# Streaming encoder layer on 8 cores: another order of the plan's steps, and the spatial mix's bias added by VectorE in PSUM

### What does this kernel compute?

```python
def gmlp_spatial(v, w_s, b_s):
    ...
    w = jnp.where(mask[None], w_s[:, :lc, :lc], 0).astype(v.dtype)
    mixed = jnp.einsum('gts,bnsgd->bntgd', w, vs) + b_s[:, :lc].T[None, None, :, :, None]
    return mixed.reshape(bsz, L, GMLP_WIDTH)

def hybrid_layer(...):
    ...
    h = rms_norm(x, g_pre) * (1 + scale[:, None]) + shift[:, None]
    z, xbc, dt_raw, u, v, gt = jnp.split(h @ w_in, [i1, i2, i3, i4, i5], axis=-1)
    xbc, conv_new = causal_conv(xbc, conv_prev, conv_w, conv_b)
    ...
    y, ssm_new = ssd_scan(xs, dt, a, bm, cm, ssm_prev)
    ssd_out = (y + d_skip[:, None] * xs).reshape(bsz, L, SSD_WIDTH) * jax.nn.silu(z)
    v_n = layer_norm(v, g_v, beta_v)
    gmlp_out = jax.nn.silu(gt) * u * gmlp_spatial(v_n, w_s, b_s)
    mix = jnp.concatenate([ssd_out, gmlp_out], axis=-1) @ w_out
    out = x + gate[:, None] * rms_norm(mix, g_post)
```

### What does the change do?

The entries of the plan stand in another order in both parts. `mx` no longer starts each half of psQ with a matmul of the identity and the bias tile Rhl: its eight matmuls each start their own region. `me` has a new first instruction, which adds Rhl to psQ in place on VectorE, and then, after a wait on a new semaphore, the multiplication as before. The waits for Rhl's two sources are repeated on VectorE.

```diff
--- before.py
+++ after.py
@@ -77,34 +77,34 @@
         full = 0 <= m < n
         mn = m_ok(m + 1)
         mp1 = 0 <= m - 1 < n
+        add(scan, "tf", fp, 0)
+        add(ct(0), "xb", g, ct(0, 1))
         add(scan, "hd", fp)
-        add(scan, "tf", fp, 0)
         add(scan, "xd", fp, 0)
+        add(ct(0), "xa", g, ct(0, 1))
+        add(mp1, "mx", m - 1, 1)
+        add(ml, "ge", m, 0)
+        add(scan, "xd", fp, 1)
+        add(ct(0), "tp", g, ct(0, 1))
+        add(mp1, "me", m - 1, 1)
+        add(scan, "tf", fp, 1)
         add(cv, "hc", g)
-        add(ct(0), "xb", g, ct(0, 1))
-        add(ct(0), "xa", g, ct(0, 1))
-        add(scan, "tf", fp, 1)
-        add(scan, "xd", fp, 1)
         add(ml, "g", m, 0)
-        add(ct(0), "tp", g, ct(0, 1))
-        add(ml, "ge", m, 0)
-        add(mp1, "mx", m - 1, 1)
-        add(mp1, "me", m - 1, 1)
         add(scan, "tb", fp)
         add(scan, "bt", fp)
         add(f_ok(fn), "sq", "F", fn)
+        add(f_ok(fn), "rv", "F", fn)
         add(ml, "v", m, 0)
-        add(f_ok(fn), "rv", "F", fn)
         add(ct(0), "sl", g, ct(0, 1))
         add(ml, "u", m, 0)
         add(ml, "vs", m, 0)
         add(ml, "ue", m, 0)
+        add(ct(1), "xa", g, ct(1, 1))
         add(scan, "ms", fp)
+        add(ml, "vn", m, 0)
+        add(ct(1), "xb", g, ct(1, 1))
+        add(scan, "hu", fp)
         add(f_ok(fn), "xs", "F", fn)
-        add(ct(1), "xb", g, ct(1, 1))
-        add(ct(1), "xa", g, ct(1, 1))
-        add(ml, "vn", m, 0)
-        add(scan, "hu", fp)
         add(conv or ml, "dt", k)
         add(conv or ml, "dq", k)
         add(ml, "g", m, 1)
@@ -113,49 +113,49 @@
         add(conv or ml, "dp", k)
         add(k == GATE_AT(n), "gt", 0)
         add(ct(2), "xb", g, ct(2, 1))
+        add(conv or ml, "cu", k)
         add(ct(2), "xa", g, ct(2, 1))
-        add(conv or ml, "cu", k)
         add(conv or ml, "ce", k)
         add(f_ok(fn), "tr", "F", fn, 0)
-        add(f_ok(fn), "ev", "F", fn, 0)
         add(ml, "u", m, 1)
         add(ml, "ue", m, 1)
+        add(f_ok(fn), "ev", "F", fn, 0)
         add(ct(2), "tp", g, ct(2, 1))
         add(ct(1), "sl", g, ct(1, 1))
+        add(k < 2, "ws", k, 0)
         add(f_ok(fn), "tr", "F", fn, 1)
+        add(mn, "sq", "M", m + 1)
         add(f_ok(fn), "ev", "F", fn, 1)
-        add(k < 2, "ws", k, 0)
-        add(mn, "sq", "M", m + 1)
+        add(mn, "rv", "M", m + 1)
+        add(full, "v", m, 1)
+        add(ct(2), "sl", g, ct(2, 1))
+        add(ct(3), "xa", g, ct(3, 1))
+        add(ct(3), "xb", g, ct(3, 1))
+        add(ml, "g", m, 2)
+        add(full, "vs", m, 1)
         add(k < 2, "ws", k, 1)
-        add(full, "v", m, 1)
-        add(mn, "rv", "M", m + 1)
-        add(ct(2), "sl", g, ct(2, 1))
-        add(ct(3), "xb", g, ct(3, 1))
-        add(ct(3), "xa", g, ct(3, 1))
-        add(full, "vs", m, 1)
         add(mn, "xs", "M", m + 1)
-        add(ml, "g", m, 2)
+        add(mn, "tr", "M", m + 1, 0)
         add(ml, "ge", m, 2)
         add(ct(3), "tp", g, ct(3, 1))
-        add(full, "vn", m, 1)
-        add(mn, "tr", "M", m + 1, 0)
+        add(ml, "ue", m, 2)
         add(mn, "ev", "M", m + 1, 0)
         add(ml, "u", m, 2)
-        add(ml, "ue", m, 2)
         add(k < 2, "ws", k, 2)
         add(ct(4), "xb", g, ct(4, 1))
+        add(full, "vn", m, 1)
         add(ct(4), "xa", g, ct(4, 1))
         add(ct(3), "sl", g, ct(3, 1))
-        add(ml, "g", m, 3)
         add(ml, "ge", m, 3)
         add(ct(4), "tp", g, ct(4, 1))
+        add(ml, "g", m, 3)
         add(mn, "tr", "M", m + 1, 1)
         add(mn, "ev", "M", m + 1, 1)
-        add(ml, "mx", m, 0)
+        add(ml, "ue", m, 3)
+        add(ml, "me", m, 0)
         add(ml, "u", m, 3)
         add(ct(4), "sl", g, ct(4, 1))
-        add(ml, "ue", m, 3)
-        add(ml, "me", m, 0)
+        add(ml, "mx", m, 0)
         if first:
             add(True, "xb", g, 5)
             add(True, "xa", g, 5)
@@ -223,32 +223,32 @@
             s_ = 0 <= a < n or (a == n and j == 0)
             o_ = 0 <= c < n or (c == n and t == 0)
             p = 3 * j
+            conv(p, "tp")
+            add(s_, "hd", a, j)
+            sconv(*((0, 1) if j == 0 else ()))
+            add(s_, "lx", a, j)
+            add(s_, "tb", a, j)
+            add(s_, "bt", a, j)
             conv(p, "xb", "xa")
             add(o_, "o", c, t, 0)
-            sconv(*((0, 1) if j == 0 else ()))
-            conv(p, "tp")
-            add(s_, "hd", a, j)
             add(s_, "tx", a, j)
-            add(s_, "lx", a, j)
+            conv(p, "sl")
             add(o_, "o", c, t, 1)
             sconv(*((2, 3) if j == 0 else ()))
+            add(s_, "em", a, j, 0)
+            add(s_, "mc", a, j)
+            add(j == 1 and i < n, "hc", n + i + 1)
             conv(p + 1, "xb", "xa")
-            conv(p, "sl")
-            add(s_, "mz", a, j)
-            add(s_, "tb", a, j)
-            add(s_, "bt", a, j)
             add(s_, "cb", a, j)
-            add(s_, "mc", a, j)
+            add(o_, "o", c, t, 2)
             conv(p + 1, "tp")
-            add(o_, "o", c, t, 2)
             sconv(*((4, 5) if j == 0 else ()))
             add(i == n and j == 0, "sl", 2 * n, 5)
-            add(s_, "zs", a, j)
+            add(s_, "mz", a, j)
             add(s_, "sg", a, j, 0)
             add(s_, "ew", a, j, 0)
-            add(s_, "em", a, j, 0)
-            add(j == 1 and i < n, "hc", n + i + 1)
             add(i == n and j == 0, "shd")
+            add(s_, "zs", a, j)
             add(o_, "o", c, t, 3)
             add(s_, "ms", a, j)
             add(s_, "sg", a, j, 1)
@@ -256,26 +256,26 @@
             add(s_, "em", a, j, 1)
             add(s_, "hu", a, j)
             add(o_, "oe", c, t)
-            add(zv and j == 0, "gl", i)
-            add(i == 1 and j == 0, "gg")
 
             nxt = (a, 1) if (j == 0 and a < n) else (a + 1, 0)
             add(s_ and a < n, "m2", *nxt)
+            conv(p + 1, "sl")
+            add(i == 1 and j == 0, "gg")
+            conv(p + 2, "tp")
+            add(s_, "ye", a, j, 0)
+            zs_ = (2 * j, 2 * j + 1) if i < n else (0, 1, 2, 3) if (i == n and j == 0) else (None, None)
             conv(p + 2, "xb", "xa")
-            conv(p + 1, "sl")
-            conv(p + 2, "tp")
-            zs_ = (2 * j, 2 * j + 1) if i < n else (0, 1, 2, 3) if (i == n and j == 0) else (None, None)
             add(zv and zs_[0] is not None, "z", i, zs_[0])
             add(zv and zs_[0] is not None, "ze", i, zs_[0])
+            add(zv and j == 0, "gl", i)
             add(s_, "ym", a, j, 0)
-            add(s_, "ye", a, j, 0)
             for z_ in zs_[1:]:
                 add(zv and z_ is not None, "z", i, z_)
                 add(zv and z_ is not None, "ze", i, z_)
+
+            add(s_, "ye", a, j, 1)
             add(s_, "ym", a, j, 1)
-            add(s_, "ye", a, j, 1)
             conv(p + 2, "sl")
-
         add(i < n, "hl", i + 1)
         add(i == 1, "gl", 0)
         half(0, b, 1)
@@ -511,6 +511,7 @@
         d_wx = [d_wx, sem("d_wx1"), sem("d_wx2")]
         d_x = [sem("d_x0"), sem("d_x1")]
         d_hM, d_gc, d_wss = [sem("d_hM0"), sem("d_hM1")], [sem("d_gc0"), sem("d_gc1")], sem("d_wss")
+        bias_sum = sem("bias_sum")
         d_seg, d_gvs, d_bvs, d_vns = (sem(x) for x in ("d_seg", "d_gvs", "d_bvs", "d_vns"))
         d_hl, d_gl, d_g5, d_sc = [sem("d_hl0"), sem("d_hl1")], [sem("d_gl0"), sem("d_gl1")], sem("d_g5"), sem("d_sc")
         d_res, d_y = [sem("d_res0"), sem("d_res1")], [sem("d_y0"), sem("d_y1")]
@@ -1077,13 +1078,10 @@
                         e.wait_ge(d_wss, 32)
                     e.wait_ge(vg_full, N["vn"][("vn", s, j)])
                     for hf in range(2):
-                        e.matmul(psQ[:, hf * 512:(hf + 1) * 512], lhsT=identB,
-                                 rhs=(Rhl_s if s == n else Rhl)[:, 4 * hf:4 * hf + 4, :],
-                                 start=True, stop=False)
                         for q in range(4):
                             gr = 4 * hf + q
                             r = e.matmul(psQ[:, gr * 128:(gr + 1) * 128], lhsT=vhat[j][:, gr * 128:(gr + 1) * 128],
-                                         rhs=(WsT_s if s == n else WsT)[:, gr, :], start=False, stop=(q == 3))
+                                         rhs=(WsT_s if s == n else WsT)[:, gr, :], start=True, stop=True)
                         r.then_inc(q_full, 1)
                 elif kind == "mz":
                     _, s, j = step
@@ -1564,7 +1562,14 @@
                     js = slice(j * 128, (j + 1) * 128)
                     b_, n_ = g_use[("u", s, 3)]
                     e.wait_ge(g_free[b_], n_)
+                    if s == 0 and j == 0:
+                        e.wait_ge(o_free, o_use[("ws", 1, 2)])
+                    if s == n:
+                        e.wait_ge(d_wss, 32)
                     e.wait_ge(q_full, q_full_at(("mx", s, j)))
+                    psq = psQ[:].rearrange("p (g t) -> p g t", g=8)
```

(2 more changed lines are left out.)

### What did one profiled run look like?

One profiled execution on the slowest core, in us unless ns is written; L12 is line 12 of the kernel. 1 busy time (PEld: TensorE's weight loads), 2 busy tenths in 40 slices (PEclk: granted clock), 3 DMA queues, 4 the chain that ended last, 5 costly groups with the idle time before them and its releaser, 6 DMA issues.

```text
span 1602.4 us, 34306 instructions; the slowest of 8 cores (1596.4 to 1602.4 us)
## 1 busy us (share of the span) xinstructions
PE 1407.8 (88%) x11841; PEld 999.9 (62%) x11958; DVE 1015.0 (63%) x2076; ACT 858.9 (54%) x1489; POOL 631.4 (39%) x478
## 2 busy tenths in 40 slices
PE   5667999889898889998977999999999999999766
PEld 2345767667666776676754666666666666666542
DVE  0256756767767677765644667666677767666633
ACT  1246545655565555554543466666655666666531
POOL 0201212222222222212124366666666666666564
PEclk9768999999999999999997999999999999999987
DMA  8995212334344222211124222211222222212112
GB/s 238 198 186 170 81 40 74 100 106 107 87 100 106 80 80 80 80 54 61 49 76 118 75 80 80 76 58 67 80 80 80 80 80 80 80 68 72 41 62 105
DMA packets 75735, 144.82 MB, mean 90 GB/s; under 512 B 9613, under 2 KB 46487, under 8 KB 75567
## 3 DMA queue, kind: packets, MB, share of 16 engines
q1 hardware_dynamic: 55599, 104.31, 19.6%
q0 software_dynamic: 19968, 38.31, 11.2%
HBM read 121.02 MB, written 38.39 MB: 99 GB/s over the span
## 4 chain that ended last, share of the span: by engine, by line
PE 49%; DVE 25%; issue 9%; ACT 6%; POOL 5%; DMA 4%; DVEq 0%; SPq 0%; ACTq 0%; POOLq 0%; another core or an unknown queue 0%
PE psG L923 13%; PE psX L959 11%; DVE acc L1488 11%; PE psO L1155 8%; PE psO L982 5%; POOL EW L860 3%; DVE tmpo L1700 3%; DVE ZS L1667 2%; DMA wx<-w_in 2%; ACT EW L1388 2%; DVE xs L1419 2%; ACT hM L1236 1%; DVE stats L1543 1%; ACT L1287 1%; PE psQ L1085 1%
## 5 line engine op out<-in xcount | busy, mean ns | idle before, releaser
L1488 DVE SCALAR_TENSOR_TENSOR acc<-psX,smallc,acc 128x256 f32<-128x256 f32 (+1 forms) x1092 | 443.0, 471 | 88.1 <-ACT acc L1259 88.1
L959 PE MATMUL psX<-hT,wx 128*128 128x259 bf16 (+1 forms) x2912 | 364.3, 279 | 47.7 <-DVE acc L1488 41.5
L1259 ACT ACTIVATE acc<-psX,smallc 128x256 f32<-128x256 f32 (+1 forms) x364 | 198.5, 561 | 303.6 <-PE psX L959 303.2
L959 PEld LDWEIGHTS psX<-hT,wx 128*128 128x128 bf16 x2912 | 281.3, 99 | 125.0 <-issue 60.8
L860 POOL TENSOR_TENSOR EW<-EW,mCBT 128x1024 bf16<-128x1024 bf16 x66 | 139.6, 2127 | 202.5 <-ACT EW L1388 202.4
L755 POOL TENSOR_TENSOR small<-small,smallc 128x2 f32<-128x2 f32 (+1 forms) x33 | 23.0, 697 | 383.2 <-DVE small L1429 383.2
L923 PE MATMUL psG<-hM,wg 128*128 128x256 bf16 (+1 forms) x1088 | 127.9, 271 | 37.6 <-ACT hM L1236 17.7
L923 PEld LDWEIGHTS psG<-hM,wg 128*128 128x128 bf16 x1088 | 101.6, 99 | 55.3 <-issue 44.0
L923 PE MATMUL psG<-hM,wu 128*128 128x256 bf16 (+1 forms) x1088 | 126.4, 269 | 5.1 <-ACT EX L1304 3.4
L923 PE MATMUL psG<-hT,wz 128*128 128x256 bf16 (+1 forms) x1088 | 128.5, 272 | 1.4 <-ACT bufB L1346 1.1
L1155 PE MATMUL psO<-wout,gC 128*128 128x512 bf16 x494 | 122.2, 391 | 7.2 <-DVE tmpo L1700 5.5
(11 more groups left out here) (183 smaller groups left out, 2244.0 us busy)
## 6 DMA issues: line engine op xcount, KB each, us to landing
xin<-xp SPq DMA_DIRECT2D x32, 512.0 KB, 4.4
xin<-xc SPq DMA_DIRECT2D x32, 512.0 KB, 4.6
res<-xc SPq DMA_DIRECT2D x32, 512.0 KB, 4.6
yc<-res POOLq DMA_DIRECT2D x32, 512.0 KB, 4.0
ada<-w_ada SPq DMA_DIRECT2D x8, 1024.0 KB, 11.8
ht_scr<-hM SPq DMA_DIRECT2D x16, 512.0 KB, 2.7
gc_scr<-bufC SPq DMA_DIRECT2D x16, 512.0 KB, 2.6
hT<-ht_scr SPq DMA_DIRECT2D x16, 512.0 KB, 4.4
```

Of the source, the lines that this page charges most:

```text
L959: r = e.matmul(dst, lhsT=wx[:, kc, (2 * t + c) * 128:(2 * t + c + 1) * 128], rhs=hT[g % 2][:, kc, 4:132] if g == 2 * n else hT[g % 2][:, k ...
L1259: e.activation(out=dst, in_=src, func=AF.Identity, scale=cw[:, i, 3:4], bias=cb[:, i:i + 1]).then_inc(acc_full, 1)
L1488: op = e.scalar_tensor_tensor(out=dst, in0=src, scalar=cw[:, i, k:k + 1], in1=dst, op0=ALU.mult, op1=ALU.add)
```

### How fast was the old version?

| | before |
|---|---|
| median of 3 runs | 1607.15 us (1605.45 to 1607.49) |
| the profiled execution's own time | 1604.11 us |
| its span on the slowest core | 1602.4 us |
| TensorE busy | 1407.8 us, 88% |
| VectorE busy | 1015.0 us, 63% |
| ScalarE busy | 858.9 us, 54% |
| GpSimd busy | 631.4 us, 39% |

### What happened to the run time?

Change in run time: -0.51%.

The changed kernel takes 0.9949 of the time before (95% interval 0.9931 to 0.9966): 0.5% faster, about 8 us, where 25 us were forecast. Three of its six executions, in which one die ran at a lower granted clock, enter no ratio or time here; the other three took 1596.4, 1598.8 and 1599.8 us.

A forecast was written before the change was run, and what follows sets the result against it. TensorE was taken to bound the first part, busy 233.66 of 260 us. Terms 0.86 + 0.9 + 0.4 - 0.5 gave about 1.65 us a round, 26 us over 16 rounds: 1582 us, 1562 to 1606 in 8 of 10 cases.

The forecast's parts named there:

- VectorE goes from 30.3 to about 32.7 us of a round and still has room: Part 1: the added VectorE pass over psQ takes 1.22 us a chunk, 2.4 us a round, and VectorE has room.
- psQ held 1.2 us longer: Part 1: the added pass holds psQ 1.2 us longer, ahead of readers that come later.
- Two matmuls fewer a chunk: Part 1, mix: removing two 512-column matmuls a chunk saves 0.43 us, 0.86 us a round, all on TensorE's path.
- The order's two terms: Part 1: hM eviction ahead of second v normalisation saves 0.9 us a round; mix before g cuts its wait by 0.4.
- 0.5 us a round taken back for a longer wait for the taps: Part 1: psX's matmuls wait longer on the acc taps behind a fuller VectorE, a loss of 0.5 us a round.
- Part 2, put at 0 +- 6 us: Second part: no mix, TensorE busy 510.64 of 540 us, only its order changes; 0 +- 6 us.
- The rival, that VectorE's queue paces the first part: Part 1: added 2.4 us a round come through, less 0.86; 1632 us, half likelier, 1618 us; slower 0.13.

### Why the prediction had the direction right and the size wrong

The prediction said 1582 us, 1562 to 1606; the kernel got faster, inside that range, but by 8 us instead of 25. The direction came out right because the new order gave more than was put on it; the other half of the change, forecast as a gain, was a loss, and on that the forecast had luck.

**The main cause.** The change is two changes that work against each other. The new order alone takes 0.9832 (0.9814 to 0.9849) of the time before, about 27 us less. Adding the bias by VectorE instead of by two identity matmuls a chunk makes it slower in either order: from 0.9832 to 0.9949 (0.9931 to 0.9966) in the new order, about 19 us, and from 1 to 1.0153 (1.0136 to 1.0170) in the old one, about 25 us. The prediction took that exchange for a gain, 0.86 us a round of matmuls against 0.5 us of longer waits.

**"VectorE goes from 30.3 to about 32.7 us of a round and still has room": the step that failed.** Room in the mean was taken for room where the pass stands, and psQ held 1.2 us longer was put at nothing, its readers being said to come later. The new pass measures 1.23 us, as forecast, but it stands in a chain on VectorE: the u product, the bias pass and the multiplication on psQ, and then either psQ itself, which the next mix needs, or the pass over XDD (which frees a psG bank) and the convolution taps (which free psX). With the bias left out altogether the kernel takes 0.9797 (0.9772 to 0.9822) in the new order, so the passes cost 0.9949 against 0.9797, about 24 us, and the matmuls that they replace only 0.9832 against 0.9797, about 6 us. The passes lift a steady round from between 40.1 and 40.5 us to 41.3, by about 1.0 us where 0.5 was forecast, and the round with the slow clock, told below, adds 5.9 us once: together 554.4 - 535.5 = 18.9 us over 13 rounds of part 1. The trace of the changed kernel shows the price as waits of TensorE, six of each in 260 us: for psQ ahead of a mix, 3.8 us, absent before, and for the taps, 9.3 us where the new order alone has 6.9.

**Two matmuls fewer a chunk, 0.43 us, or 0.86 us a round, all on TensorE's path: nearly right.** Their removal was worth 0.56 us of a round in the new order and 0.74 in the old, against 0.86 forecast. In the new order one wait of TensorE that was not there with the matmuls, for a tile of GpSimd, came with it (1.0 us in 260); where the rest went is not shown.

**The order's two terms, 0.9 us a round off the wait for the hM eviction and 0.4 off the wait of g for XDD: right in kind, and too small.** TensorE's waits for hM, the input of g, v and u (8.2 us in 260), and for XDD (4.7 us) are gone from its list in the new order alone, and small new waits for the sigmoid tile (2.8 us) stand there instead. A steady round fell from 42.5 to about 40.85 us by order alone, 1.7 us. That `me`, made longer, would eat the rest of this term missed that `me` also holds psQ: the second mix of a pair, which the new order puts ahead of g of the next round, now waits for it.

**0.5 us a round taken back for a longer wait for the taps: the right size for that wait, and half of the price.** The wait went from 5.9 to 9.3 us for six rounds, 0.57 us each; with the new order alone it is 6.9, so about 0.4 of this is the passes'. The term stood for the whole price of the passes, about 1.0 us in a steady round; the wait for psQ, 0.6 us a round, is what it left out.

**Not in the prediction at all: one round in which 1.7 us of delay cost 6.** In two rounds VectorE's minimum over dtw began 0.26 us behind GpSimd's product and took 1.91 us instead of 0.20; in steady rounds it starts 0.1 us ahead of it, and in the same order with the bias by matmuls it is ahead in every round and never takes more than 0.26 us. In the first of the two rounds this cost nothing, as TensorE had other matmuls to run. In the second TensorE then idled 3.62 us, its granted clock was at the lower level for 10.2 us on seven of the eight cores, and the round took 47.2 us instead of 41.3. With `xs` back ahead of `vn` in these two rounds the minimum took 0.20 us, the clock stayed up, the round took 41.3 us and the kernel 0.9882 (0.9867 to 0.9896) of the time before. So this round is part of the price of the passes in this order.

**Part 2, put at 0 +- 6 us: held.** Its 13 steady rounds gave 3.2 us, by order alone; with part 2's old order put back they took 551.8 us instead of 548.3.

**The rival, that VectorE's queue paces the first part and its added 2.4 us a round come through whole: true of the old order, partly of the new.** With the passes in the old order the 13 rounds took 30.9 us more than without a bias, 2.4 us a round. A round went from 41.8 us without a bias to 43.1 with the passes, and to 44.8 and more where the clock fell for 3.4 us, and g's wait for XDD grew from 0.8 to 2.1 us, by one pass. In the new order about 1 us came through in a steady round.

**The sum.** Forecast: 16 rounds at 1.65 us, 26 us. Measured in one execution of each kernel, medians of the cores: 13 rounds gave 564.0 - 554.4 = 9.6 us, twelve at about 1.2 us less the 4.6 us by which the one with the slow clock is longer than a round before; part 2 gave 3.2 us; 2.4 us were lost ahead of the first `me` and 2.7 us between the parts. The 2.4 us are no loss that the change is shown to cause: with the same steps up to there, two variants of the changed kernel had their first `me` at 180.5 and 180.8 us, where it came at 183.1 in the changed kernel and at 180.7 before. Of the 2.7 us the passes are the likely cause, but it is not shown: from the last state update of part 1 to part 2's first ZS it took 105.5 to 107.2 us in the three kernels with the new order of part 1 and the passes, and 107.8 with the old order and the passes, against 101.7 to 104.5 in the four without them; which wait lengthens it was not looked into. The 8 us of the ratio follow the slowest core: the median core took 1586.9 to 1592.2 us in the changed kernel and 1600.0 us before, in the profiled execution, 8 to 13 us less.

### What carries over to other kernels?

Ask of a pass that moves from TensorE to another engine not how full that engine is, but who waits at the spot where the pass stands: here each pass stood between a product and the buffer that the next matmuls needed, and the passes cost more on VectorE, 79% busy, than the matmuls' removal saved on TensorE, 92% busy (24 us against 6). When a change bundles an exchange with a new order, time each alone; one half can hide a loss in the other. And look at single rounds beside the mean: one late instruction cost 5.9 us, as much as five rounds had gained.

### What did the runs show of the hardware that was not expected?

A VectorE instruction of 0.20 us (minimum with a constant, SBUF to SBUF, 128x64 f32) that began while GpSimd multiplied 128x1024 in SBUF took 1.91 us and ended with GpSimd's instruction, in both rounds where the two met in that order, on all eight cores; started 0.1 us ahead of GpSimd's, it took 0.20. The Trainium skill, "SBUF — State Buffer", section "Who interferes with whom", says that VectorE's `tensor_scalar`, where its operands allow a mode that uses two ports, contends with GpSimd for a shared pair of ports, and that the one that issues first holds the pair for its whole instruction while the other is blocked. The trace agrees in that the one that began later ended 0.05 us behind the earlier; in which mode the minimum ran is not shown.

The granted clock made small delays large. After a wait of TensorE of 3.62 us in one round it was at the lower level (1.2 GHz) for 10.2 us on seven cores and for 3.4 us on the eighth, where the round took 44.5 us instead of 47.2; with that wait at 1.32 us it fell on none. In the old order with VectorE's passes, where the longest wait for XDD was 2.1 us, it fell, for 3.4 us in nearly all cases, in seven to ten of 13 rounds of part 1, by core, and most of these took 1.7 us more than the others (44.8 for 43.1); with that wait at 0.8 us, in the kernel before and in the old order without a bias, it fell in none of the 13.
